# Two tiles' gate products moved ahead of the last banded products, and gates and LayerNorm taken by token block

## What was changed

- The gate products of tiles 0 and 1 (`EARLY`), all three blocks, are issued after the banded products of pair 6 and ahead of those of pair 7. Their SiLU goes to a buffer of its own (`EG`).
- Each of the 16 tiles' gate weights has a place of its own (`GATE_AT`; tiles 14 and 15 take those of 0 and 1 once these are used); the twelve loads after the first four are issued one after the other, and the eight loads of output weights follow them.
- The other gate products, LayerNorm, both SiLUs and `z` go block by block (`Z`), the gate's SiLU two tiles ahead. From the first step of the output projection on, three `z` and three gate products are issued for each projection step, until all 48 are done. Gate products of block 2 take PSUM banks of the projection's ring.
- LayerNorm of a block waits for its own block's statistics, no longer for all three. The last 4 squares are all ScalarE's. The next layer's squares go to buffers of their own (`SQ`).
- `ret_columns` and `ret_decays` of the next layer move from projection steps 2 and 5 to steps 13 and 16. First loads of the retention layer wait for other events, as their buffers now hold gate weights.

```diff
+        WAF = [w[:].rearrange("p w k m -> p (w k m)") for w in WA]
+        FSB = [f[:].rearrange("p d v -> p (d v)").bitcast(BF16) for f in FST]
+        ADF = [a[:].rearrange("p k m -> p (k m)") for a in ADA]
+        GATE_AT = [(WAF[0], 0), (WAF[0], 1), (WAF[1], 0), (WAF[1], 1), (AR[:, 36864:37888], 0), (WB[0][:, 2560:3584], 0), (FSB[1], 0), (FSB[1], 1),
+                   (ADF[0], 0), (ADF[1], 0), (WB[1], 0), (WB[1], 1), (WB[1], 2), (WB[1], 3), (WAF[0], 0), (WAF[0], 1)]
+        EG = [WB[0][:, i * T:(i + 1) * T] for i in range(2)]
+        YB = [ARF[:].bitcast(BF16)[:, 5120 + i * 512:5632 + i * 512] for i in range(2)]
+        SQ = [FSB[0][:, i * 512:(i + 1) * 512] for i in range(4)]
+        LNT = [(FST[0][:, 0, :], FST[0][:, 1, :]), (TF[2], TF[3]), (RSB[:, 0:256], RSB[:, 256:512])]
...
-        GATES = [(ct, bi) for ct in range(12) for bi in BI] + [(ct, bi) for bi in BI for ct in range(12, 16)]
+        EARLY = (0, 1)
+        Z = [(ct, bi) for bi in BI for ct in range(16)]
+        def z_before(i):
+            return 16 if i < 0 else min(48, 19 + 3 * i)
+        def gates_before(i):
+            return 16 if i < 0 else min(48, z_before(i) + 5)
+        def gate_slot(n):
+            ct, bi = Z[n]
+            return (14 * bi + ct - 2) % 4
...
@@ TensorE, conv_layer
                     for k in range(2):
                         conv_dw(l, 2 * pr + k)
                         mod_drain(mods_after(pr, 2 + k))
+                    if pr == 6:
+                        for ct in EARLY:
+                            for bi in BI:
+                                conv_gate(l, ct, bi)
...
-                for ct, bi in GATES:
...
-                tail(l, lambda ft, bi: conv_o(l, ft, bi))
+                n = 0
+                for i, (ft, bi) in enumerate([(None, None)] + STEPS, -1):
+                    while n < gates_before(i):
+                        if Z[n][0] not in EARLY:
+                            conv_gate(l, *Z[n])
+                        n += 1
+                    if i >= 0:
+                        conv_o(l, ft, bi)
+                    if i >= 3:
+                        rms_sum(l + 1, *STEPS[i - 3])
+                for kt, bi in STEPS[-3:]:
+                    rms_sum(l + 1, kt, bi)
+
+            def conv_gate(l, ct, bi):
+                t0, n = BLKS[bi]
+                pg = claim(("g", l, ct, bi), ring=TAIL if bi == 2 and ct not in EARLY else CONV)
+                q.wait_ge(wg_in[ct], ("g", l, ct))
...
@@ ScalarE, conv_layer
+                    if pr == 6:
+                        for ct in EARLY:
+                            for bi, (t0, n) in enumerate(BLKS):
+                                q.wait_ge(u8_in[0], ("u8", l, 6))
+                                q.wait_ge(pe_done, ("g", l, ct, bi))
+                                e.activation(out=EG[ct][:, t0:t0 + n], in_=ps[banks.where[("g", l, ct, bi)]][:, :n], func=AF.Silu).then_inc(*act_done.mark(("free", ("g", l, ct, bi))))
...
+                z = 0
+                for i in range(-1, 11):
+                    while z < z_before(i):
+                        if z == 0:
+                            conv_silu_gate(l, 2)
+                            conv_silu_gate(l, 3)
+                        if z >= 2 and z + 2 < 48 and Z[z + 2][0] not in EARLY:
+                            conv_silu_gate(l, z + 2)
+                        conv_silu(l, j, z)
+                        z += 1
+                    if i >= 0:
+                        rms_square(l + 1, *STEPS[i])
+                tail(l, {13: lambda: ret_columns(l + 1, j), 16: lambda: ret_decays(l + 1, 0)}, 11)
...
@@ VectorE, conv_layer
+                z = 0
+                for i in range(-1, 11):
+                    while z < z_before(i):
+                        conv_affine(l, z)
+                        if z == 1:
+                            conv_shift(l, 2)
+                        if z >= 1:
+                            conv_z(l, *Z[z - 1])
+                        z += 1
...
+                    if i >= 0:
+                        out_add(l, ("o", l) + STEPS[i], *STEPS[i])
+                tail(l, lambda ft, bi: out_add(l, ("o", l, ft, bi), ft, bi), {13: lambda: ret_columns(l + 1), 16: lambda: ret_decays(l + 1, 0)}, 11)
...
@@ weight loads
             def conv_wg(l, j, ct):
-                q.wait_ge(pe_done, ("g", l, ct - 4, 2) if ct >= 4 else ("b", l, 14 + ct // 2, 2))
+                if ct < 4:
+                    q.wait_ge(pe_done, ("b", l, 14 + ct // 2, 2))
+                elif ct == 5:
+                    q.wait_ge(u8_in[0], ("u8", l, 6))
+                elif ct in (6, 7):
+                    q.wait_ge(dve_done, ("free", ("a", l, 15, 2)))
+                elif ct in (8, 9):
+                    q.wait_ge(pe_done, ("mod", l + 1, 12 + ct))
+                elif ct in (10, 11, 12, 13):
+                    q.wait_ge(u8_in[1], ("u8", l, 7))
+                elif ct in (14, 15):
+                    q.wait_ge(pe_done, ("g", l, ct - 14, 2))
...
-                for ct in range(16):
+                for ct in range(4, 16):
                     conv_wg(l, j, ct)
-                    if ct % 2 == 1:
-                        conv_wo(l, j, ct // 2)
+                for ft in range(8):
+                    conv_wo(l, j, ft)
```

More of the change, by code:

```diff
@@ L333, in build_program @@
         wx_in = [Count(nc, f"wx_in{k}", 16) for k in range(2)]
-        wg_in = [Count(nc, f"wg_in{k}", 16) for k in range(4)]
+        wg_in = [Count(nc, f"wg_in{k}", 16) for k in range(16)]
         cwo_in = [Count(nc, f"cwo_in{k}", 16) for k in range(8)]
@@ L361, in sq_done, with squares @@
         def sq_done(l, i):
-            return (dve_done if i % 2 else act_done), ("csq", l) + SUMS[i]
+            return (dve_done if i % 2 and i < 44 else act_done), ("csq", l) + SUMS[i]
+        def squares(l):
+            return SQ if l % 2 == 1 else TB
         def ab_weights(l, ct, w):
@@ L374, in mods_after, with slot_user @@
             return 0 if pr == 0 and k < 3 else 2 if k == 3 and 1 <= pr <= 5 else 1
-        GATES = [(ct, bi) for ct in range(12) for bi in BI] + [(ct, bi) for bi in BI for ct in range(12, 16)]
+        EARLY = (0, 1)
[7 more added lines that the diff above has]
+            return (14 * bi + ct - 2) % 4
+        def slot_user(n):
+            before = [m for m in range(n) if Z[m][0] not in EARLY and gate_slot(m) == gate_slot(n)]
+            return before[-1] if before else None
         def gate_weights(ct):
-            return WA[ct // 2 % 2][:, ct % 2]
+            at, k = GATE_AT[ct]
+            return at[:, k * 1024:(k + 1) * 1024].rearrange("p (k m) -> p k m", k=8)
         def todo_of(l):
@@ L419, in rms_sum @@
                 q.wait_ge(act_done, ("sq", l, bi, kt))
-                e.matmul(pst[:, :n], lhsT=ONESD[:], rhs=TB[kt % 4][:, :n], start=(kt == 0), stop=(kt == 7)).then_inc(*pe_done.mark(("sqmm", l, bi, kt)))
+                e.matmul(pst[:, :n], lhsT=ONESD[:], rhs=squares(l)[kt % 4][:, :n], start=(kt == 0), stop=(kt == 7)).then_inc(*pe_done.mark(("sqmm", l, bi, kt)))
             def rms_sums(l, bi):
@@ L484, in conv_layer @@
                     e.matmul(p2[:, :n], lhsT=ONESI[:], rhs=TB[i % 4][:, :n], start=(ct == 0), stop=(ct == 15)).then_inc(*pe_done.mark(("csqmm", l, i)))
-                for ct, bi in GATES:
[L486 to L491, removed]
-                tail(l, lambda ft, bi: conv_o(l, ft, bi))
+                n = 0
[14 more added lines that the diff above has]
+                q.wait_ge(wg_in[ct], ("g", l, ct))
+                for kt in range(7):
+                    e.matmul(pg[:, :n], lhsT=gate_weights(ct)[:, kt, :], rhs=HT[:, kt, t0:t0 + n], start=(kt == 0), stop=False)
+                e.matmul(pg[:, :n], lhsT=gate_weights(ct)[:, 7, :], rhs=HT[:, 7, t0:t0 + n], start=False, stop=True).then_inc(*pe_done.mark(("g", l, ct, bi)))
             def conv_o(l, ft, bi):
@@ L677, in rms_square @@
                 elif l % 2 == 1:
-                    q.wait_ge(dve_done, ("z", l - 1, 15, 2))
+                    q.wait_ge(dve_done, ("nmr", l - 1, 0))
                 elif l > 0:
                     q.wait_ge(pe_done, ("ro", l - 1, H - 1, 9))
-                e.activation(out=TB[kt % 4][:, :n], in_=XT[:, kt, t0:t0 + n], func=AF.Square).then_inc(*act_done.mark(("sq", l, bi, kt)))
+                e.activation(out=squares(l)[kt % 4][:, :n], in_=XT[:, kt, t0:t0 + n], func=AF.Square).then_inc(*act_done.mark(("sq", l, bi, kt)))
             def rms_rs(l, bi):
@@ L689, in rms_rs @@
                     q.wait_ge(dve_done, ("xn", l, bi - 1, 7))
+                elif l % 2 == 1:
+                    q.wait_ge(dve_done, ("nmr", l - 1, 2))
                 e.activation(out=rs, in_=ps[PSTATS[bi]][:, :n], func=AF.Ln, bias=EPSC[:], scale=1.0).then_inc(*act_done.mark(("free", ("ms", l, bi))))
@@ L738, in conv_square, with tail @@
                 e.activation(out=by_phase(TB[i % 4], bi), in_=conv_out(ct, bi), func=AF.Square).then_inc(*act_done.mark(("csq", l, bi, ct)))
-            def tail(l, after):
```

(86 more changed lines are left out.)

## What the kernel has to compute

```python
def layer_norm(x, g, b):
    mu = jnp.mean(xf, axis=-1, keepdims=True)
    var = jnp.mean(jnp.square(xf - mu), axis=-1, keepdims=True)
    y = (xf - mu) * lax.rsqrt(var + EPS) * g + b

def conv_mixer(h, w_in, dw, dw_b, ln_g, ln_b, w_out):
    a, b, g = jnp.split(h @ w_in, 3, axis=-1)          # 1024 -> 3 x 2048 channels
    u = a * jax.nn.sigmoid(b)
    u = lax.conv_general_dilated(u, dw[:, None, :], ..., feature_group_count=D_INNER) + dw_b   # width 31
    u = jax.nn.silu(layer_norm(u, ln_g, ln_b))
    return (u * jax.nn.silu(g)) @ w_out                # 2048 -> 1024

# every layer
h = rms_norm(x, norm_g[i]) * (1.0 + scale) + shift
x = x + gate * mixer(h)
```

## Where the time went without the edit

| what (profiled execution, slowest core) | us |
|---|---|
| time, median of 3 runs | 1638.37 |
| span of the profiled execution | 1633.3 |
| span of the 8 cores | 1624.9 to 1633.3 |
| TensorE (PE) busy | 1508.3 (92%) |
| VectorE (DVE) busy | 952.7 (58%) |
| ScalarE (ACT) busy | 855.0 (52%) |
| chain that ended last: share of PE, DVE, DMA | 72%, 10%, 6% |
| first convolution layer: first gate product, first projection product | 284.16, 358.05 |
| second convolution layer: the same two | 1073.29, 1147.11 |
| one 512-column step of L1126, L1128, L1070 on DVE, start to start (320.74 to 322.34) | 1.60 |

### Its profile

How to read it: one execution, slowest core, us unless ns; L and a number is a source line. 1 busy time by engine, 2 the same in 40 slices (tenths; PEclk the granted TensorE clock), 3 DMA queues, 4 the chain that set the end, 5 groups by cost and what they waited for, 6 DMA issues and landing times.

```text
span 1633.3 us, 29558 instructions; the slowest of 8 cores (1624.9 to 1633.3 us)
## 1 busy us (share of the span) xinstructions
PE 1508.3 (92%) x9624; PEld 833.6 (51%) x9624; DVE 952.7 (58%) x1838; ACT 855.0 (52%) x1769; POOL 171.2 (10%) x287
## 2 busy tenths in 40 slices
PE   1699997999999999999878999899999999999995
PEld 0366665544544545545435666645454455454552
DVE  1444434992646675765864344379545667666686
ACT  2723335774555737456472233467554674554844
POOL 4012210110000000001301121111000000010000
PEclk9799998999999999999999999999999999999998
DMA  9778886654045562627734898645602726164243
GB/s 208 124 130 156 147 149 109 101 81 103 1 104 143 110 149 33 156 71 161 138 58 82 142 169 156 118 84 98 129 1 47 199 46 156 59 142 117 75 94 129
DMA packets 131523, 182.68 MB, mean 112 GB/s; under 512 B 11952, under 2 KB 59056, under 8 KB 131120
## 3 DMA queue, kind: packets, MB, share of 16 engines
q0 software_dynamic: 59968, 94.91, 37.3%
q1 hardware_dynamic: 71408, 85.89, 17.6%
HBM read 206.18 MB, written 47.19 MB: 155 GB/s over the span
## 4 chain that ended last, share of the span: by engine, by line
PE 72%; DVE 10%; DMA 6%; issue 5%; ACT 4%; SPq 1%; DVEq 0%; ACTq 0%; POOL 0%; POOLq 0%
PE ps L434 15%; PE ps L523 12%; PE ps L502 8%; PE ps L514 7%; PE ps L599 5%; PE ps L446 5%; PE ps L574 3%; DVE TFS L1126 3%; DMA XT<-xT 3%; PE ps L435 2%; DVE AR L1070 2%; PE ps L600 2%; PE ps L524 2%; PE ps L560 2%; PE ps L559 2%
## 5 line engine op out<-in xcount | busy, mean ns | idle before, releaser
L523 PE MATMUL ps<-WB,HT 128*128 128x512 bf16 x1120 | 267.8, 379 | 11.2 <-DVE AR L1172 7.3
L434 PE MATMUL ps<-HT,WA 128*128 128x512 bf16 (+1 forms) x1260 | 260.6, 349 | 14.3 <-ACT HT L703 8.4
L1075 DVE SCALAR_TENSOR_TENSOR XT<-ps,MOD,XT 128x512 f32<-128x512 f32 (+1 forms) x240 | 151.2, 658 | 104.6 <-PE ps L504 56.5
L434 PEld LDWEIGHTS ps<-HT,WA 128*128 128x128 bf16 x1260 | 122.5, 99 | 122.1 <-issue 22.2
L523 PEld LDWEIGHTS ps<-WB,HT 128*128 128x128 bf16 x1120 | 108.2, 98 | 143.0 <-issue 16.4
L1030 DVE TENSOR_TENSOR WB<-ps,FST 128x512 bf16<-128x512 f32 (+1 forms) x96 | 57.7, 602 | 202.7 <-ACT FST L719 199.3
L719 ACT ACTIVATE FST<-ps 128x512 f32<-128x512 f32 (+1 forms) x96 | 50.3, 525 | 223.8 <-PE ps L435 217.9
L502 PE MATMUL ps<-AR 128*128 128x512 bf16 (+1 forms) x720 | 137.6, 343 | 1.9 <-DVE TFS L1128 1.9
L490 PE MATMUL ps<-HT,WA 128*128 128x512 bf16 (+1 forms) x672 | 136.3, 343 | 3.2 <-ACT TB L790 2.1
L514 PE MATMUL ps<-HT,WA 128*128 128x512 bf16 (+1 forms) x672 | 135.5, 343 | 2.0 <-DVE AR L1172 2.0
L681 ACT ACTIVATE TB<-XT 128x512 bf16<-128x512 f32 (+1 forms) x120 | 63.8, 555 | 107.0 <-DVE XT L1075 77.5
(11 more groups left out here) (194 smaller groups left out, 2580.6 us busy)
## 6 DMA issues: line engine op xcount, KB each, us to landing
st<-FST SPq DMA_DIRECT2D x160, 256.0 KB, 2.6
WA<-cwin POOLq DMA_DIRECT2D x92, 256.0 KB, 5.5
WB<-rwvg POOLq DMA_DIRECT2D x16, 1024.0 KB, 11.5
AR<-WB SPq DMA_DIRECT2D x128, 90.0 KB, 6.4
ADA<-adaw POOLq DMA_DIRECT2D x32, 256.0 KB, 7.1
FST<-adaw POOLq DMA_DIRECT2D x32, 256.0 KB, 7.2
AR<-cwout POOLq DMA_DIRECT2D x16, 512.0 KB, 6.4
WA<-rwqk POOLq DMA_DIRECT2D x32, 256.0 KB, 6.4
```

The lines of the kernel that those rows point to most:

```text
L434: e.matmul(pa[:, :n], lhsT=w[:, kt, :], rhs=HT[:, kt, t0:t0 + n], start=(kt == 0), stop=False)
L523: e.matmul(pv[:], lhsT=HT[:, kt, t * 128:(t + 1) * 128], rhs=wv[:, kt, :], start=(kt == 0), stop=False)
L1075: e.scalar_tensor_tensor(out=XT[:, ft, t0:t0 + n], in0=pbank(key)[:, :n], scalar=MODS[l][:, 16 + ft, cond_of(bi):cond_of(bi) + 1], in1=XT[ ...
```

## Measured

Run time went up by 0.6%.

The change made the kernel slower: 1647.97 us (median of 5 runs) against 1638.37 us, ratio 1.006 with a 95% interval of 1.0047 to 1.0074. The prediction was 1621 us, faster. In some executions the cores of one die ran at a lower clock; the ratios, and all times and differences in the parts behind this one, leave them out, and without them the medians are 1638.3 us before, 1646.9 us after and 1637.2 us for the kernel before as measured again beside the experiments.

A forecast was written before the change was run, and what follows sets the result against it. It took TensorE as the bound in the two convolution layers, its idle stretches as the gain: 17 - 4 + 9 - 2 - 3 = 17 us, 1638.4 to 1621 us, between 1609 and 1632, faster 0.90.

The forecast's parts named there:

- the price of the added transfers: Convolution layers: 1.5 MB of further gate weights moving beside the last pair's awaited transfer, charged 4 us for both layers.
- the block order: First gate product to output projection: TensorE sets the pace instead of VectorE, 9 us less 2 for both layers.
- Two tiles' products cover the wait for the last pair's transfer: Before the last banded products: 8.64 us of gate products cover the wait whole and keep the clock, 17 us gained.
- Second transfer: Transfer into `C` for the statistics: no term in the sum; held statistics appear only in the slower case.
- the way to the other side: Gate and output weights land last pair's transfers 10 us later per layer, decays delay normalisation: 1643 us; slower 0.05.
- Later decays cost 3 us: Retention columns and decays moved among the last blocks' normalisation: charged 1.5 us a layer, as an estimate.
- Retention gives nothing back: Retention layers behind the convolution: bound by TensorE, so nothing there gives the gain back.

## Review

### Why the prediction was wrong

The main cause of the slowdown is DMA traffic. The change issues the gate weights of later tiles early and the output weights in one go, and they run beside the two transfers that TensorE waits for at the end of the convolution: the one that lays out the last pair for its banded products, and the one into `C` for LayerNorm's statistics. With six of the gate-weight loads held back until the first of these had landed, and the output weights until the second, the same kernel took 1624.26 us against 1646.9, and was 13 us faster than the kernel before. With those six loads alone (1.5 MB a layer) added to the kernel before, it took 1655.15 us against 1637.2.

The step of the prediction that failed is the price of the added transfers: 4 us were charged for them, they cost 14 us at the first transfer, and at the second, where nothing was charged, another 7 (both layers together). A gain from the block order of 7 us, of which 1.2 came, was the other large miss.

Point by point:

- *Two tiles' products cover the wait for the last pair's transfer, worth 17 us in both layers.* The size was nearly right; that the transfer lands as early as before was not. In the changed kernel it landed later by about as much as the products last (8.64 us): from the last a/b product to the last banded products it took 20.9 us in the first layer, against 12.2 + 8.64 = 20.8 with nothing covered. With the six gate-weight loads held back it took 14.9 us, and the products behind ran at the full granted clock of 1.00 (3.00 us for 40; before, 5.49 us at 0.50). Together that is worth (12.2 + 8.64 - 14.9) + (9.1 - 7.2) = 7.8 us in the first layer and 7.0 in the second, 14.8 us in the mean of the cores, where 17 were forecast.
- *The added transfers cost 4 us for both layers.* This step failed. It was read from the DMA share of 0.62 over a stretch of 21.5 us, an average over quiet microseconds and those of the transfer that counts, in which the DMA engines were already 80% busy and more (before the change, from about 247 to 257 us). With these loads held back, the two stages from the last a/b product to the statistics took 14.4 us less in both layers together (20.9 + 9.2 down to 14.9 + 7.5 in the first, 19.8 + 9.0 to 14.9 + 7.2 in the second), and the kernel took 1632.78 us, 14.1 less. Added to the kernel before, the same loads cost 18.0 us.
- *Second transfer.* The sum had no term for the transfer into `C`. Weights that crowd the last pair's transfers and hold the statistics were named only as the way to the other side, with 1643 us and a chance of 0.05 for slower. Four MB of output weights beside it made the statistics 2.6 and 4.5 us longer, 7.1 us in the mean of the cores. With the output weights held back until that transfer had landed, the statistics took 17.7 us in both layers (18.5 and 18.1 before), which is 8.3 us less, and the kernel took 1635.31 us, 11.5 us less.
- *Block order gains 9 - 2 = 7 us.* It gained 0.6 us a layer: 137.8 us from the first gate product behind the statistics to the end of the projection, where 147.0 - 8.64 = 138.4 would be no gain. TensorE's work there is 14 tiles' gate products and the projection, which took 73.2 us before: 14 x 4.32 + 73.2 = 133.7 us. So some 4 us of idle stayed. In the slowest core 1.85 us of it is the first projection waiting for VectorE, and 1.29 us the sixth projection product waiting for a bank that ScalarE had not emptied. VectorE's step is one tile in 1.73 us (326.62 to 328.35), the same as TensorE's gate product of 512 columns (1.72), and it starts 6.6 us behind (303.50 against 296.9). With a block's 16 tiles all due before the first projection, that lag has only 20 gate products (34.5 us) over it; the first projection came 36.3 us after the first gate product in the mean of the cores. Before, VectorE's lag was waited for at the end of the gate stage (1.00 us ahead of the first projection) and in short waits within it; now it is waited for at the first projection. This account is read from the traces; no run changed the block order alone.
- *Later decays cost 3 us.* They cost nothing at the hand-over: from the end of the projection to the first retention product it is 1.5 us on most cores before and after (1.8 on the rest).
- *Retention gives nothing back.* Layer 1 and the hand-over took 2.3 us more in the mean of the cores (417.0 against 414.7). With both groups of loads held back it took 414.6, with the same retention code and the same late decays. In the kernel before with nothing but the six loads added it took 416.0. Single cores lie between 413.3 and 421.3 there over the six kernels profiled here. What makes these 2.3 us was not tested and stays open.

In sum, by the mean of the cores: 1.2 us up to the end of the first layer's a/b products, 7.1 in the two statistics, 2.3 in layer 1, -1.2 in the block order, and nothing gained where 14.8 could have been. That is 9.4 us; the mean span of the cores grew by 9.1 (1628.8 to 1637.9), and the median time by 8.6 (1638.3 to 1646.9). The 1.2 us at the start stand in the kernel before with the six loads added as well, so they don't come from the new order; what makes them was not tested. Put into the forecast, the same figures give 1621 + 10.4 (the first loads at 14.4, not 4) + 7.1 (second transfer) + 5.8 (block order at 1.2, not 7) + 2.2 (cover at 14.8, not 17) + 2.3 (layer 1) + 1.2 (start) - 3 (decays) = 1647 us.

The Trainium skill, "DMA: Bandwidth & Descriptors", section "Issuing engines are not separate DMA queues", says that transfers started by any engine end up on the same 16 DMA engines and interleave. The traces agree: the pieces of the transfer issued by SyncE took 5.7 us to land in the median with two gate-weight loads of GpSimd's queue beside them, and 11.5 us with eight. The same page of the Trainium skill, section "Queues, rings and completion order", has each DMA engine take turns between the queues it has work for; the transfer into `C` fits that, landing in 11.7 us beside a backlog of 4 MB, which itself took 18.9 us in the median, and in 5.5 us without it.

### What to carry to other kernels

Work put over a wait for a transfer covers it only if the same change doesn't make the transfer land later: look at every load that the change issues earlier, also those of later work, and at when it is issued against the transfer. Here the moved products' own weights were there in time; loads for later tiles took the gain. A load that is needed late should wait for the transfer that is needed now, even where its buffer has long been free; here two such waits turned a loss of 9 us into a gain of 13. A DMA share averaged over a stretch says nothing of the few microseconds in which the critical transfer runs; read it for those alone.

### What had not been expected of the hardware

Six loads of 256 KB each lengthened a wait for 0.72 MB from 6.8 to 14.4 us: 7.6 us, which is near 1.5 MB at the rate of about 200 GB/s in the busy slices of that run (an estimate from these two numbers). It is the kernel before with nothing but these loads added. By that estimate the critical transfer paid for nearly all the bytes issued beside it, not for half of them. The clock cost the same after the longer wait: the 40 banded products behind it took 5.49 us at a granted clock of 0.50 after a wait of 6.83 us, and also after one of 14.41 us; 4.25 us at 0.68 after one of 6.25 us; and 3.00 us at 1.00 without a wait.
